# Opening of a hybrid mixer kernel: gains spread by TensorE, matmuls on zeros, two chunks in column halves

**Trace summary.** The page is one execution under the profiler, slowest core; times in us unless marked ns, Lnnn a source line. Parts: engine busy times, 40 slices in busy tenths (PEclk is TensorE's granted clock), DMA queues, the critical chain, the costliest instruction groups (busy, mean ns, idle before and its releaser), DMA issues.

```text
span 288.8 us, 4473 instructions; the slowest of 8 cores (283.5 to 288.8 us)
## 1 busy us (share of the span) xinstructions
PE 250.0 (87%) x1388; PEld 118.3 (41%) x1388; DVE 159.5 (55%) x256; ACT 104.0 (36%) x185; POOL 110.6 (38%) x153
## 2 busy tenths in 40 slices
PE   0237669998989999999998999999989999999890
PEld 0223325544544444444443444444434444444330
DVE  0342360368665763488755743787557414555573
ACT  3171203443542356434332366054323432222131
POOL 0274985088651229860001289800012693000121
PEclk9999959999999999999999999999999999999997
DMA  6989999999600559000000790000003400000033
GB/s 162 253 177 148 162 179 205 204 206 208 127 0 3 188 191 311 9 0 2 1 2 0 260 314 10 0 1 0 3 0 124 169 4 0 2 0 1 0 138 158
DMA packets 10648, 28.33 MB, mean 98 GB/s; under 512 B 3712, under 2 KB 4736, under 8 KB 9728
## 3 DMA queue, kind: packets, MB, share of 16 engines
q1 hardware_dynamic: 8512, 19.51, 21.1%
q0 software_dynamic: 2112, 8.52, 18.1%
HBM read 27.30 MB, written 9.24 MB: 127 GB/s over the span
## 4 chain that ended last, share of the span: by engine, by line
PE 65%; POOL 10%; DMA 10%; DVE 5%; issue 5%; ACT 2%; SPq 1%; DVEq 0%; POOLq 0%; ACTq 0%
PE pP L336 43%; PE pO L378 19%; DMA w_in_bf<-w_in 6%; DMA xt<-xp 4%; POOL s2buf L774 4%; POOL s4buf L774 2%; DVE hsb L646 1%; PE pT L315 1%; POOL s8buf L774 1%; ACT junk L438 1%; POOL rx L732 1%; POOL s16buf L774 1%; POOL rx L729 1%; DVE A L625 1%; PE pW L346 1%
## 5 line engine op out<-in xcount | busy, mean ns | idle before, releaser
L336 PE MATMUL pP<-hT,w_in_bf 128*128 128x512 bf16 x768 | 176.5, 384 | 7.1 <-DMA w_in_bf<-w_in 5.1
L336 PEld LDWEIGHTS pP<-hT,w_in_bf 128*128 128x128 bf16 x768 | 74.1, 99 | 93.7 <-issue 11.6
L378 PE MATMUL pO<-w_out_bf,mix 128*128 128x512 bf16 x256 | 57.0, 379 | 3.4 <-DVE hsb L646 3.0
L729 POOL TENSOR_SCALAR rh<-ssh 128x1 f32<-128x1 f32 (+1 forms) x17 | 3.2, 190 | 130.3 <-ACT junk L438 130.3
L378 PEld LDWEIGHTS pO<-w_out_bf,mix 128*128 128x128 bf16 x256 | 24.3, 98 | 34.1 <-issue 6.5
L438 ACT ACTIVATE junk<-hsb 128x1024 bf16<-128x1024 f32 (+1 forms) x17 | 18.0, 1057 | 49.2 <-DVE hsb L646 49.2
L646 DVE TENSOR_TENSOR hsb<-pO,xt 128x512 f32<-128x512 f32 x32 | 21.7, 689 | 20.2 <-PE pO L378 20.0
L490 ACT ACTIVATE sa<-pP 128x512 f32<-128x512 f32 x16 | 9.6, 597 | 46.9 <-PE pP L336 46.9
L620 DVE TENSOR_TENSOR sa<-pP,sa 128x512 f32<-128x512 f32 x16 | 11.0, 690 | 27.7 <-PE pP L336 27.7
L655 DVE SCALAR_TENSOR_TENSOR hsb<-hsb,rh,fgb 128x1024 f32<-128x1024 f32 (+1 forms) x17 | 22.4, 1315 | 5.3 <-POOL rh L732 5.3
L566 DVE SCALAR_TENSOR_TENSOR xsb<-xt,rx,gb 128x1024 bf16<-128x1024 f32 x12 | 16.7, 1392 | 13.8 <-POOL rx L732 13.8
(11 more groups left out here) (71 smaller groups left out, 206.8 us busy)
## 6 DMA issues: line engine op xcount, KB each, us to landing
xt<-xp SPq DMA_DIRECT2D x16, 512.0 KB, 6.1
yp<-hsb SPq DMA_DIRECT2D x16, 512.0 KB, 2.9
w_in_bf<-w_in POOLq DMA_DIRECT2D x5, 1024.0 KB, 22.3
w_out_bf<-w_out POOLq DMA_DIRECT2D x2, 1024.0 KB, 36.9
w_in_bf<-w_in POOLq DMA_DIRECT2D x4, 256.0 KB, 6.9
gb<-ng SPq DMA_DIRECT2D x1, 512.0 KB, 6.8
fgb<-fg SPq DMA_DIRECT2D x1, 512.0 KB, 12.4
v_ext_s<-sp SPq DMA_DIRECT2D x1, 480.0 KB, 12.5
```

Of the source, the lines that this page charges most:

```text
L336: ins = t.matmul(bank[:, 0:n], lhsT=w_in[:, off + kc * width:off + kc * width + 128], rhs=hT_of(b)[:, kc, 0:n], start=(kc == 0), stop=(kc ...
L378: ins = t.matmul(pO[h][0:m, :], lhsT=mix_of(b)[:, kc, c0:c0 + m], rhs=w_out[:, h, kc, :], start=(i == 0), stop=(i == 7))
L729: t.tensor_scalar(out=dst[0:m, gs:gs + 1], in0=src[0:m, gs:gs + 1], scalar1=1.0 / D, scalar2=EPS, op0=ALU.mult, op1=ALU.add).then_inc(p_ow ...
```

**Starting point.**

| | us |
|---|---|
| three runs | 291.17, 290.05, 291.31 (median 291.17) |
| profiled execution, time | 290.36 |
| its span, slowest core (1) | 288.8 |
| spans of the 8 cores | 283.5 to 288.8 |
| TensorE matmul busy | 250.0 (87%) |
| VectorE / GpSimd / ScalarE busy | 159.5 / 110.6 / 104.0 |

**Computes.**

```python
h    = rmsnorm(x) * norm_g                       # x: 2048 x 1024 a core
proj = h @ w_in                                  # 1024 x 3072: b, c, u, za, v, zb of 512 each
cu   = c * u
y_a  = b * conv3(cu) * silu(za)
pooled = trailing_mean(v, windows 2, 4, 8, 16 by group of 128) - v
y_b  = (pooled @ pool_w[g]) * pool_scale * silu(zb)
out  = rmsnorm(x + concat(y_a, y_b) @ w_out) * final_g
```

**Modification.** The replicated gains are replaced by one row of 2048 values, which TensorE spreads over 128 partitions by f32 matmuls with a row of ones (into the banks of pP, copied out by VectorE and ScalarE). TensorE multiplies zeros before and between the first steps. Sub-tiles 0 to 3 are normalised, transposed and evacuated in halves of 512 channels, the first half by ScalarE, the second by VectorE. The chunks v3 and v2 of block 0 are projected in two halves of 256 tokens, the first before the transposes of sub-tiles 2 and 3. The sample's v chunks follow all four of the prompt's. zb's weights come in two pieces, and GpSimd issues all pieces of w_in before the window sums, the first ones between the rstd of sub-tiles 0 to 3. On the SP queue the small loads (cw, psc, sp, sc) wait for zb's first piece, x4 and x5 for the piece of j = 1, x6 and x7 for that of j = 2.

```diff
-W_PIECES = [[(COL_V + 128 * g, 128)] for g in GS_DOWN] + [[(COL_ZB, 512)]] + [
+W_PIECES = [[(COL_V + 128 * g, 128)] for g in GS_DOWN] + [[(COL_ZB + 256, 256)], [(COL_ZB, 256)]] + [
...
+            def spread_gains(i):
+                pe.wait_ge(m_g, 32)
+                pe.wait_ge(p_id.sem, p_id.n("ones"))
+                t.matmul(pP[i][:, :], lhsT=ones[:, :], rhs=xt[4 + i // 2][0:1, (i % 2) * 512:(i % 2 + 1) * 512], start=True,
+                         stop=True).then_inc(pe_g.up(i), 1)
+
+            def keep_busy(n):
+
+                pe.wait_ge(d_init.sem, d_init.n("zeros"))
+                for _ in range(n):
+                    t.matmul(pP[3][:, :], lhsT=hT[1][:, 1, 0:128], rhs=hT[1][:, 0, :], start=True, stop=True)
+
+            def first_transposes(gs):
...
+                for h in range(2):
+                    pe.wait_ge(d_xs.sem, d_xs.n((gs, h)))
+                    for kc in range(4 * h, 4 * h + 4):
+                        ins = t.transpose(out=first_bank(gs, h)[:, kc - 4 * h, :], in_=xsb[gs % 2][:, kc * 128:(kc + 1) * 128],
+                                          identity=ident_bf[:, :])
...
+            def project_half(kind, i, half):
...
+                pe.wait_ge(m_w[piece], 16)
+                for gs in (2 * half, 2 * half + 1):
+                    pe.wait_ge(a_ev.sem, a_ev.n(gs))
+                    pe.wait_ge(d_ev.sem, d_ev.n(gs))
+                for kc in range(NKC):
+                    ins = t.matmul(bank[:, half * 256:(half + 1) * 256], lhsT=w_in[:, off + kc * width:off + kc * width + 128],
+                                   rhs=hT[0][:, kc, half * 256:(half + 1) * 256], start=(kc == 0), stop=(kc == NKC - 1))
...
-            for gs in range(4):
-                transposes(gs, gs % 2, alt=(gs % 2 == 1))
+            keep_busy(6)
+            spread_gains(0)
+            spread_gains(1)
+            keep_busy(9)
+            first_transposes(0)
+            spread_gains(2)
+            keep_busy(4)
+            first_transposes(1)
+            spread_gains(3)
+            project_half("v", 3, 0)
+            first_transposes(2)
+            project_half("v", 2, 0)
+            first_transposes(3)
+            project_half("v", 3, 1)
+            project_half("v", 2, 1)
+            for g in GS_DOWN[2:]:
+                project(0, "v", g)
+                if g == 1:
+                    transposes(16, 0)
             for g in GS_DOWN:
-                project(0, "v", g)
-                if g == 3:
-                    transposes(16, 0)
                 project(S, "v", g)
...
             rstd("x", 0)
+            w_piece(0)
             rstd("x", 1)
-            pool.wait_ge(*x_landed(2))
-            w_piece(0)
+            w_piece(1)
             rstd("x", 2)
+            w_piece(2)
             rstd("x", 3)
-            for k in range(1, 4):
-                w_piece(k)
+            w_piece(3)
+            w_piece(4)
+            w_piece(5)
+            w_piece(6)
             t.dma_start(out=pw[:], in_=pw_d).then_inc(m_pw, 16)
             rstd("x", 16)
-            w_piece(4)
-            w_piece(5)
+            w_piece(7)
+            w_piece(8)
+            w_piece(9)
             for g in GS_DOWN:
                 window_sums(0, g)
-                if g > 0:
-                    w_piece(9 - g)
...
-            load_x(0)
-            t.dma_start(out=gb[:], in_=ng_d).then_inc(m_g, 16)
-            for gs in (1, 2, 3, 16):
+            for gs in (0, 1, 2, 3, 16):
                 load_x(gs)
+            sp.wait_ge(m_w[4], 16)
             t.dma_start(out=cw[:], in_=cw_d).then_inc(m_const, 16)
...
-            t.dma_start(out=fgb[:], in_=fg_d).then_inc(m_const, 16)
-            sp.wait_ge(m_w[4], 16)
+            sp.wait_ge(pe_g.sem, pe_g.n(3))
+            sp.wait_ge(m_w[7], 16)
             load_x(4)
             load_x(5)
-            sp.wait_ge(m_w[5], 16)
+            sp.wait_ge(m_w[8], 16)
             load_x(6)
             load_x(7)
```

More of the change, by code:

```diff
@@ L104, in build_program @@
     sp_d = din("sp", [128, 4, 15 * NS]).ap()
-    ng_d = din("ng", [128, D]).ap()
+    gains_d = din("gains", [1, 2 * D]).ap()
     win_d = din("w_in", [128, W_TOT]).ap()
@@ L110, in build_program @@
     wout_d = din("w_out", [128, NKC * D]).ap()
-    fg_d = din("fg", [128, D]).ap()
     yp = dout("yp", [SEQ, D]).ap()
@@ L138, in build_program @@
         neghalf = sb("neghalf", [128, 1])
+        ones = sb("ones_row", [1, 128])
         tmpfix = sb("tmpfix", [128, 16])
@@ L172, in build_program, with first_bank @@
         pT3 = pT[:].rearrange("p (k t) -> p k t", k=NKC)
-        pO0b3 = pO[0].bitcast(BF16)[:].rearrange("p (k t) -> p k t", k=NKC)
+        first_banks = [[pT[:, 0:512], pO[0].bitcast(BF16)[:, 0:512]],
+                       [pW.bitcast(BF16)[:, 0:512], pO[1].bitcast(BF16)[:, 0:512]]]
+        def first_bank(gs, h):
+            return first_banks[gs % 2][h].rearrange("p (k t) -> p k t", k=4)
         def rows(gs):
@@ L221, in build_program @@
         for b in range(4):
-            CHUNKS += [(x, "v", g) for g in GS_DOWN for x in GROUP[b]]
+            CHUNKS += [(x, "v", g) for x in GROUP[b] for g in GS_DOWN]
             CHUNKS += [(x, "zb", g) for g in GS_DOWN for x in GROUP[b]]
@@ L228, in build_program @@
         OUTS = [0, 1, 16, 2, 3] + list(range(4, 16))
+        HALVES = [(gs, h) for gs in range(4) for h in range(2)] + [16] + list(range(4, 16))
         BG = [(x, g) for b in range(4) for x in GROUP[b] for g in GS_DOWN]
@@ L236, in build_program @@
         SQ += [("x", gs) for gs in range(12, 16)] + [("h", gs) for gs in range(8, 16)]
-        pe_tr = Count(sem("pe_tr"), SUBS)
+        pe_g = Count(sem("pe_g"), range(4))
+        pe_tr = Count(sem("pe_tr"), HALVES)
         pe_ch = Count(sem("pe_ch"), CHUNKS)
@@ L244, in build_program @@
         a_sq = Count(sem("a_sq"), SQ)
-        a_ev = Count(sem("a_ev"), [gs for gs in SUBS if gs not in (1, 3)])
+        a_g = Count(sem("a_g"), [2, 3])
+        a_ev = Count(sem("a_ev"), SUBS)
         a_ch = Count(sem("a_ch"), [c for c in CHUNKS if c[1] in ("v", "zb", "u", "za")])
         a_t1 = Count(sem("a_t1"), BJ)
-        d_init = Count(sem("d_init"), ["halo"])
-        d_xs = Count(sem("d_xs"), [0, 1, 2, 3, 16] + list(range(8, 16)))
-        d_ev = Count(sem("d_ev"), [1, 3])
+        d_init = Count(sem("d_init"), ["zeros", "halo"])
+        d_g = Count(sem("d_g"), [0, 1])
+        d_xs = Count(sem("d_xs"), [k for k in HALVES if k not in range(4, 8)])
+        d_ev = Count(sem("d_ev"), range(4))
         d_ch = Count(sem("d_ch"), [c for c in CHUNKS if c[1] in ("c", "b")])
@@ L260, in build_program @@
         d_own = Steps(sem("d_own"))
-        p_id = Count(sem("p_id"), ["neghalf", "bf"])
+        p_id = Count(sem("p_id"), ["neghalf", "ones", "bf"])
         p_rx = Count(sem("p_rx"), SUBS)
@@ L300, in _, with transposes @@
             pe = Engine(t)
-            def transposes(gs, q, alt=False):
+            def spread_gains(i):
[8 more added lines that the diff above has]
+            def first_transposes(gs):
+                pe.wait_ge(p_id.sem, p_id.n("bf"))
+                if gs >= 2:
+                    pe.wait_ge(a_ev.sem, a_ev.n(gs - 2))
+                    pe.wait_ge(d_ev.sem, d_ev.n(gs - 2))
+                for h in range(2):
[3 more added lines that the diff above has]
+                                          identity=ident_bf[:, :])
+                    ins.then_inc(pe_tr.up((gs, h)), 1)
+            def transposes(gs, q):
                 m = rows(gs)
-                bank = pO0b3 if alt else pT3
                 if gs in (4, 5, 6, 7):
@@ L308, in transposes @@
                     pe.wait_ge(d_xs.sem, d_xs.n(gs))
[L309 to L313, removed]
+                if gs == 16:
+                    pe.wait_ge(d_ev.sem, d_ev.n(2))
+                pe.wait_ge(a_ev.sem, a_ev.n(gs) - 1)
                 for kc in range(NKC):
-                    ins = t.transpose(out=bank[:, kc, 0:m], in_=xsb[q][0:m, kc * 128:(kc + 1) * 128],
+                    ins = t.transpose(out=pT3[:, kc, 0:m], in_=xsb[q][0:m, kc * 128:(kc + 1) * 128],
                                       identity=ident_bf[0:m, 0:m])
@@ L326, in project @@
                     pe.wait_ge(evac(was).sem, evac(was).n(was))
+                elif place < 2:
+                    pe.wait_ge(d_g.sem, d_g.n(place))
+                else:
+                    pe.wait_ge(a_g.sem, a_g.n(place))
                 piece, off, width = W_TABLE[COLS[kind] + 128 * i]
@@ L330, in project @@
                     for gs in ([16] if b == S else range(4 * b, 4 * b + 4)):
-                        if gs in (1, 3):
+                        pe.wait_ge(a_ev.sem, a_ev.n(gs))
+                        if gs < 4:
                             pe.wait_ge(d_ev.sem, d_ev.n(gs))
-                        else:
-                            pe.wait_ge(a_ev.sem, a_ev.n(gs))
                 for kc in range(NKC):
@@ L338, in project @@
                 ins.then_inc(pe_ch.up(c), 1)
```

(78 more changed lines are left out.)

**Effect.** Slower: a run takes 7.0% more time than it did.

The kernel became slower: 311.01 us median (309.24 to 311.93) against 290.61 before, ratio 1.0702 (95% interval 1.0635 to 1.077). The profiled execution took 311 us, with spans of 302.8 to 309.2 us; all eight cores are later by a similar amount.

The account below looks back on a forecast made before the run. With TensorE nearly always busy from about 75 us, the gain was how much earlier block 0's chunks run in a DMA-paced opening: u some 10 us earlier, less 2 to 3, net 8, so 283.0 us, range 278.5 to 288.0.

Parts of the forecast that it names:

- I take back 2 to 3 us, because x4 and x5 now start only after j = 1's piece: Opening, ScalarE in order at the squares of x4 and x5 while PSUM banks stay full: 2 to 3 us off the gain.
- u starts some 10 us earlier: End of the opening, block 0: with zb and j = 0's weights earlier, u was to start some 10 us sooner.
- The weights of j = 0: Opening loads, the next limit after zb: j = 0's piece to land at 39 to 40 us, against about 45 before.
- Net 8 us: Whole kernel: u's earlier start less the 2 to 3 us taken back, net 8 us, giving 283 us.
- the 1 MB of gains: Opening DMA queue: 1 MB of gains no longer loaded, worth some 4 us at about 230 GB/s.
- the v chunks were done: Opening, TensorE on block 0: the v phase to end near 27 us, against 33.4 us before.
- zb ended: Opening, after the v chunks: zb could end near 35 us, against 50.5 us as read before the change.
- The way to no gain that I named: Early weights share DMA with x2, x3; later pieces, x4 to x7, w_out hold TensorE: 291 us; within 0.5% had 0.07.

**Why the prediction was wrong.**

**The main cause: small loads moved behind the weights.** The change lets the loads of the sample's stored state (sp, sc) wait for zb's first piece, and x4 and x5 for the weights of j = 1. By then the weights keep the DMA engines full, and SP's queue gets one packet for each packet of theirs (236 against 236 in 10 us). sc, 64 KB in 512 packets, took 42.9 us to land where it had taken 11.9; ScalarE stood 24.7 us before the sample's first tap, with x4 and x5 just behind, and TensorE stood 24.15 us for ScalarE. With both loads put back at earlier places the changed kernel took 289.3 us and not 311.0. With sp and sc in a quarter of the packets, issued as late, sc landed in 13.9 us (the whole kernel then took 306.3 us, held by x4 and x5).

**The step that failed: "I take back 2 to 3 us, because x4 and x5 now start only after j = 1's piece".** The forecast charged 2 to 3 us for the late x4 and x5. I had the right instruction, ScalarE at the square of x4, and the wrong size. Each of the two tiles comes at the pace of the weights' packets, and x4's first packet moved only some 4 us after its issue: with the state loads early again, ScalarE still stood 12.86 us for x4 and 6.62 us for x5. In the old kernel this late start alone costs 13.1 us (303.75 against 290.62). The late state loads the forecast put at nothing: I saw them move and counted them neither as late nor as many packets. In the old kernel they alone cost 25.1 us (315.75). The two losses don't add, since x4 stands behind sc in the same queue: the state loads put back alone brought 8.2 us, x4 to x7 put back alone nothing (311.04, one execution), both together 21.7.

**"u starts some 10 us earlier".** The weights of j = 0 were forecast for 39 to 40 us and came at 40.9, but the lead is smaller. I had set it against a chunk at 50.5 us, taken for the end of zb; that is the c chunk, and in the kernel before zb gave way to u at 48.35 us, so the lead is 7.5 us on that core. Evacuation of the first u chunk, over all eight cores, moved from a median of 46.9 to 40.7 us.

**"Net 8 us".** Even without the two late loads the lead is not worth this. With both put back, the first u chunk is evacuated at a median of 42.7 us, the output projection of block 0 starts at a median of 80.4 us where it was 83.4, and on the slowest core at 84.5 where it was 85.9; the kernel is faster by 0.5% (ratio 0.9954, 0.992 to 0.9989). On the slowest core the lead is gone by u of j = 1, which starts at 56.36 us where it started at 56.40. TensorE on the slowest core waited 2.34 us for the weights of j = 0, 1.87 for pool_w and 1.27 for those of j = 1: the loads still set the pace. The lines of the DMA share suggest why the 1 MB of gains that is no longer loaded bought so little, first with both put back (slices of 7.2 us):

```profile
DMA  6975999999800768000000980000003300000033
```

It stays high into the slice that ends at 79 us, as before the change, but has 7 and 5 in the third and fourth slices, where the old kernel had 8 and 9. The changed kernel has the same hole, in its windows of 10 to 20 us (busy time and instructions of PE, PEld, DVE, ACT, POOL; granted clock, DMA share, GB/s):

```profile
10.00:15.00 5.00, 5.00 (x19) 2.03 (x19) 2.10 (x3) 0.18 (x1) 1.30 (x3) 1.00 0.98 197
15.00:20.00 5.00, 5.00 (x35) 2.79 (x36) 3.49 (x6) 3.32 (x7) 2.11 (x6) 1.00 0.34 50
```

In 15 to 20 us a share of 0.34 against 0.92 before is about 2.9 us of DMA time unused, and in 20 to 25 us 0.62 against 0.86 another 1.2: together about the 4 us that the forecast put on that 1 MB. GpSimd issues the third weight piece only after the rstd of x2; ScalarE squares x2 only after evacuating sub-tile 0, for which it stood 4.99 us; and its transposes came behind nine products of zeros, which took 4.02 us from 10.36 us on. The cores of the kernel with both put back differ in this: on two of them the nine products took 2.1 and 3.0 us, from 7.2 and 7.9 us on, and the DMA share of 15 to 20 us was 1.07 and 1.10; on the other six they took 4.02 us, from 8.8 us or later, and the share was 0.70 to 0.75. Those two had spans of 279.5 and 280.1 us, the six 283.0 to 287.7. That the zeros and this order cost the lead is read from the traces; no run took them away, so it is not shown and stays open.

**What held.** The opening's first part, in direction: the v chunks were done at 30 us (forecast near 27, before 33.4), and zb ended at 38.6 us (forecast near 35, before 48.5). The way to no gain that I named, later loads (x4 to x7 among them) holding TensorE again, is in part what happened, far more strongly than the 291 us put on it; the state loads were not in it.

**What to carry to other kernels.**

When a load moves behind a deep stream of large transfers, cost it in packets: its packets for each engine, times what one large packet takes, and count what stands ahead of it in its own queue. Here 64 packets an engine at 0.68 us make 43 us, and 42.9 were measured. For a few large packets this alone is too little: x4's 8 an engine were put at 6 us and took 12.5, of which some 4 passed before the first one moved. Load small strided state before the stream starts, or give it long contiguous rows. And ask which in-order engine meets the late load first, and who waits for that engine.

**What the runs showed of the hardware.**

- Two DMA queues shared the engines packet for packet: 236 and 236, and 186 and 186, in 10 us, whether SP's packets had 128 bytes or 3.5 KB. So 64 KB in 512 packets took 42.9 us, and in 128 packets of 512 bytes 13.9 us.
- Beside the weights, SP's queue moved its first packet some 4 us after the issue: x4, issued at 51.2 us in the changed kernel with the state loads early, had none before 55 us; in the kernel before, issued at 38.4 us, none before 42.5.
- After the 24.15 us wait TensorE came back at its lower clock: six matmuls of 512 columns in 2.72 us where eight take 1.89; the trace grants 0.50 from 79.7 to 82.5 us, the lower of the two levels (1.2 GHz).
